# A decoder step in one kernel: the order in which ScalarE and VectorE split the weights of the first layer's first projection

**Trace summary.** The page is one execution under the profiler, slowest core; times in us unless marked ns, Lnnn a source line. Parts: engine busy times, 40 slices in busy tenths (PEclk is TensorE's granted clock), DMA queues, the critical chain, the costliest instruction groups (busy, mean ns, idle before and its releaser), DMA issues.

```text
span 1031.2 us, 25089 instructions
## 1 busy us (share of the span) xinstructions
PE 1014.5 (98%) x10837; PEld 810.9 (79%) x10837; DVE 555.7 (54%) x980; ACT 385.5 (37%) x580; POOL 102.2 (10%) x123
## 2 busy tenths in 40 slices
PE   8899999999999999999999999999999999999996
PEld 8899999799999999999999888445544654554454
DVE  6899765588666655677977455213310331231144
ACT  6786452365555444357645145100100010010003
POOL 4113120020000001101312112000000000000000
PEclk9999999999999999999999999999999999999999
DMA  9545769756555653454668968799999999999997
GB/s 342 177 158 193 260 269 383 317 176 204 169 197 167 243 200 124 139 199 137 228 218 354 387 266 336 285 426 373 398 372 395 352 400 395 384 374 369 396 376 310
DMA packets 37808, 295.20 MB, mean 286 GB/s; under 512 B 4464, under 2 KB 4720, under 8 KB 9040
## 3 DMA queue, kind: packets, MB, share of 16 engines
q1 hardware_dynamic: 35504, 284.54, 73.0%
q0 software_dynamic: 2208, 9.23, 2.8%
HBM read 287.14 MB, written 6.58 MB: 285 GB/s over the span
## 4 chain that ended last, share of the span: by engine, by line
PE 91%; DVE 3%; ACT 2%; issue 1%; POOL 0%; POOLq 0%; DVEq 0%; ACTq 0%
PE ps L2137 33%; PE ps L1686 16%; PE ps L1687 16%; PE ps L1688 16%; PE ps L1939 1%; PE ps L1973 1%; PE ps L1959 1%; PE ps L1913 1%; PE ps L2173 1%; PE ps L2149 1%; PE ps L1831 1%; DVE wlo L1063 1%; ACT whi L663 1%; PE ps L2083 0%; PE ps L1949 0%
## 5 line engine op out<-in xcount | busy, mean ns | idle before, releaser
L1063 DVE TENSOR_TENSOR wlo<-raw,whi 128x1024 fp32r<-128x1024 f32 (+1 forms) x178 | 235.8, 1342 | 80.0 <-ACT whi L663 79.8
L1686 PE MATMUL ps<-a_hi,whi 128*128 128x264 f32 x928 | 266.6, 287 | 4.2 <-DVE wlo L1063 2.8
L1687 PE MATMUL ps<-a_lo,whi 128*128 128x264 f32 x928 | 263.8, 284 | 0.0
L1688 PE MATMUL ps<-a_hi,wlo 128*128 128x264 f32 x928 | 263.7, 284 | 0.0
L663 ACT ACTIVATE whi<-raw 128x1024 fp32r<-128x1024 f32 (+1 forms) x178 | 190.5, 1083 | 134.1 <-PE ps L1688 125.8
L1686 PEld LDWEIGHTS ps<-a_hi,whi 128*128 128x128 f32 x928 | 175.6, 189 | 6.5 <-DVE wlo L1063 3.1
L1687 PEld LDWEIGHTS ps<-a_lo,whi 128*128 128x128 f32 x928 | 175.5, 189 | 0.3
L1688 PEld LDWEIGHTS ps<-a_hi,wlo 128*128 128x128 f32 x928 | 174.8, 188 | 0.0
L2137 PE MATMUL ps<-raw,xg 128*32 128x352 f32 x1536 | 116.6, 460 | 0.0
L2137 PE MATMUL ps<-wide,xg 128*32 128x352 f32 x1536 | 115.1, 459 | 0.0
L2137 PEld LDWEIGHTS ps<-wide,xg 128*32 128x32 f32 x1536 | 50.2, 110 | 63.4 <-issue 63.4
(11 more groups left out here) (320 smaller groups left out, 1558.1 us busy)
## 6 DMA issues: line engine op xcount, KB each, us to landing
raw<-dense_in_dram SPq DMA_DIRECT2D x58, 1024.0 KB, 5.0
raw<-moe_in_dram SPq DMA_DIRECT2D x36, 1408.0 KB, 9.6
wide<-moe_in_dram SPq DMA_DIRECT2D x36, 1408.0 KB, 10.4
raw<-gu_in_dram SPq DMA_DIRECT2D x22, 1024.0 KB, 4.8
raw<-moe_in_dram SPq DMA_DIRECT2D x12, 1536.0 KB, 8.8
wide<-moe_in_dram SPq DMA_DIRECT2D x12, 1536.0 KB, 9.4
raw<-cache_in_dram SPq DMA_DIRECT2D x12, 1024.0 KB, 8.4
wcache<-cache_in_dram SPq DMA_DIRECT2D x12, 1024.0 KB, 7.1
```

Of the source, the lines that this page charges most:

```text
L1063: dve.tensor_tensor(wlo[m % 4][:, 0:w], raw[:, k % RAWS, c:c + w], whi[m % 4][:, 0:w].bitcast(f32), ALU.subtract).then_inc(lo_done, 1)
L1686: pe.matmul(out, w_hi, m_hi_, start=first, stop=False)
L1687: pe.matmul(out, w_hi, m_lo_, start=False, stop=False)
L1688: return pe.matmul(out, w_lo, m_hi_, start=False, stop=last)
```

**Old kernel.**

| what | value |
|---|---|
| median of three runs | 1032.88 us (1032.79 to 1035.61) |
| profiled execution, its own time | 1033.01 us |
| its span in the profile | 1031.2 us |
| PE busy | 1014.5 us, 98% |
| DVE, ACT, POOL busy | 555.7, 385.5, 102.2 us |
| first projection, blocks 0 to 9 | about 7 to 77 us of the span |

**Task.**

```
h = RMSNorm(x);  z = h @ w_in                 # 1024 -> 2560: [B | C | x_conv | x_lru | gate]
yA = B * dwconv3(C * x_conv)                  # short convolution, 512 channels
xc = dwconv4(x_lru) + b                       # second convolution, 512 channels
r, i = sigmoid(xc @ w_a + b_a), sigmoid(xc @ w_x + b_x)          # 8 blocks of 64
a = exp(-8 r softplus(-lambda)); u = sqrt(1 - a^2) * i * xc
h_t = a_t h_(t-1) + u_t;  yB = h * gelu(gate)
x += [RMSNorm(yA) | RMSNorm(yB)] @ w_mix_out
k, v = RMSNorm(mem) @ w_k, RMSNorm(mem) @ w_v # prompt memory, 256 rows
```

**Patch.** In the first layer both halves of the coming block are now split one behind the other on ACT, ahead of the step's other work, and on DVE the second half's low part comes right behind the emptying of the block, ahead of the step's other work. The second layer keeps its order.

```diff
-            def step(off, k, body=None, split=True):
+            def step(off, k, body=None, split=True, weights_first=False):
                 if split:
                     hi(off, k + 2, 0)
+                if split and weights_first:
+                    hi(off, k + 2, 1)
                 if body:
                     body()
-                if split:
+                if split and not weights_first:
                     hi(off, k + 2, 1)
...
-                    step(0, IN + j, do.get(j), split=l or j)
+                    step(0, IN + j, do.get(j), split=l or j, weights_first=l == 0)
...
                 read().then_inc(evac, 1)
+                if split and weights_first:
+                    lo(off, k + 2, 1)
                 if extra:
                     dve.wait_ge(evac, off + (k + 1))
                     extra()
                 if late:
                     lo(off, k + 2, 0)
-                if split:
+                if split and not weights_first:
                     lo(off, k + 2, 1)
...
-                         split=l or j)
+                         split=l or j, weights_first=l == 0)
```

More of the change, by code:

```diff
@@ L1068, in banks, with step @@
                 return ps[:, b:b + 2, 0:w]
-            def step(off, k, read, extra=None, first=None, split=True, late=False):
+            def step(off, k, read, extra=None, first=None, split=True, late=False, weights_first=False):
                 if first:
```

**Estimate beforehand.** PE was taken as the bound, busy 1014.5 of 1031.2 us, so every added gap is paid. Terms -4.64 + 0.7 + 1.8 + 3.5 + 2.3 + 1.64 = +5.3 on 1033.01 gave 1038.3 us, range 1035.4 to 1040.6.

**After the run.** The kernel now needs 0.73% more time.

The changed kernel took 1040.92 us (median of four runs, 1040.62 to 1041.27) against 1032.97 for the kernel before: 1.0073 times as long, interval 1.0056 to 1.0089. The profiled execution took 1040.73 us, 7.7 more than the one before, with a span of 1038.9. PE's busy time hardly rose, from 1014.5 to 1016.8 us; the rest went into gaps.

A forecast was written before the change was run, and what follows sets the result against it.

The forecast's parts named there:

- stall and its slow stretch go: First layer's first projection, second half of block 3: PE's 2.84 us wait for VectorE's low part and the slow half disappear, -4.64 us.
- block 4 waits for the emptying: Start of block 4: PE waits for DVE's emptying of block 2, 34.2 instead of 33.50, +0.7 us.
- first price: First gate, step 4: ACT's root for the memory's norm comes late behind a split awaiting block 4's end, +1.8 us.
- second price: Third gate, step 5: ACT's sigmoids come late behind a split awaiting block 5's end, +3.5 us.
- R: The end of block 7 on PE's timeline, 65.34 before the change; the third price is counted from it.
- third price: Fourth value block, from step 7: ACT's decay moves behind block 7's end, so DVE's low part comes late, +2.3 us.
- The clock term: Third gate: the 3.5 us wait brings one slow stretch, +1.64 us; nothing charged for waits of 1.8 and 2.3.
- Rival 3: Every new wait slows the clock: 1.64 us each also behind 1.8 and 2.3, 1041.6 us (1039.9 with one); chance 0.17.
- rival 1: No slow stretch behind the new waits, 1036.7 us; chance 0.22.
- Rival 4: Fourth value block: the decay's delay is caught up, 2.3 goes: 1036.0 us with the slow stretch, 1034.4 without; chance 0.11.
- Rival 2: DVE bounds the stage, new PE waits total under 4.6 us and the change wins: 1028.4 to 1031.9 us; chance 0.03.
- Rival 5: Block 3's second half: the old stall stays, 4.64 is not won but the prices come, over 1041 us; chance 0.02.

**Why the prediction was right, step by step, and what was mis-sized.**

The forecast of 1038.3 us lies 2.6 under the median, and the median 0.3 above 1040.6, where the prediction's range ends (as a ratio to the kernel before beside it, 1.0073, it lies on that end). The sign, the four waits and what PE waits for in each came as written; the places where the clock fell did not. By its steps, from the shifts of PE's rows:

| step | forecast | measured |
|---|---|---|
| stall and its slow stretch go, block 4 waits for the emptying | -4.64 + 0.7 = -3.94 | -3.45 |
| first price, first gates (`rt`) | +1.8 | +1.90 |
| second price, third gate (`ig`) | +3.5 | +3.56 |
| to R | 0 | +0.10 |
| third price, fourth value block (`wlo`) | +2.3 | +2.59 |
| slow clock behind a new wait | +1.64 | +1.57 |
| slow clock in the router stage | not foreseen | +1.44 |
| sum | +5.3 | +7.7 |

A step is measured as the growth of the shift, so it is more than the wait that the profile prints: by 0.25 at both gates (1.90 and 3.56 against waits of 1.65 and 3.31).

*The clock term is the one that was mis-sized.* Its step read "the 3.5 us wait is longer, so I charge it the same once". In the profiled execution that wait had no slow stretch; the wait of 2.43, to which nothing was charged, had one of 1.57, so the amount fitted by a swap of places, which is luck. The router's 1.44 came on top, 1.44 of the 2.4 us that the sum lacks. The three executions of the changed kernel show that the place is not fixed: over all kernels a wait of 2.4 us or more lowered the clock in 10 of 13 cases. Behind the two long waits together the three lost 1.57, 1.41 + 1.56 = 2.97 and 2.68 us, 2.4 on average. A charge of the slow stretch times that share for both, 2 x 0.77 x 1.6 = 2.5 us, an estimate after the fact, would have been the better term. Rival 3 (a fall behind every new wait) is wrong for the 1.65 us wait in all its five profiles, and rival 1 (none) for all three executions of the changed kernel. With the rule of the Trainium skill that the prediction weighed (TensorE: Matmul & The Clock Gate, section "HAM oscillation — how this bites in real kernels") the long waits agree as a frequent outcome (10 of 13), not a certain one, and those of up to 1.65 us do not (0 of 18). The same page, section "What's actually happening", says that the window over which the chip judges activity runs free of the kernel; that would make the falls differ between executions as they do, but no run here shows the window.

The router's fall stood in 8 of 12 profiles: in all three of the changed kernel and in neither of the two of the kernel before, but also in a kernel with the gates' waits gone and in the one with step 1 alone. Instructions there are the same in all of them. PE stands still for part of 642 to 644 us (busy 1.30 of 2.00) a few us ahead of the fall, but as much so in the kernel before (1.32 of 2.00 in 636 to 638), which has none. Why it comes in one program more than in another stays open.

*Block 4 waited 1.06 instead of 0.7.* The step said that the taps "end at 32.33 as before". They ended at 32.81: the moved low part held up a sum of POOL, and POOL's last two sums held up two taps. The rows overlap to a few hundredths; no run took POOL's sums away, so this is read and not tested.

*First and second price* are right in place, cause and size, and the runs show it: the new order on ACT alone has both, on DVE alone neither, and step 5 put back alone takes the second.

*Third price:* right in size (2.43 for 2.3) and, in the changed kernel, in its path: DVE's low half behind the decay starts at 75.49, which is R + 8.04 for the R + 8.1 of the working, after 3.24 us of standing for ACT's high half. But ACT's decay is not what the price hangs on alone. With the decay left in its old place the wait is no smaller, 3.12 and 3.28 us, since DVE then waits for the high half in step 7. Rival 4, that DVE catches the delay up, falls with the 2.43.

*Rival 2* (the change wins since DVE is the bound) falls: the stall is gone with its slow stretch, and PE then waited 8.45 us in new places, more than the 4.6 that it allowed. *Rival 5* (the stall stays) falls for this kernel; the run with ScalarE alone, which keeps the stall, shows about what it would have been, 1042.04.

**What to carry to other kernels.**

A split that overwrites a buffer still being read makes its engine wait, and on an engine that works in order it takes everything behind it along: before moving it ahead, look at what stands behind and when that is needed. Move an order only at the step where the profile shows the stall: one of nine steps brought the whole gain here (1032.0 against 1033.4), and the other eight together cost some 9 us. Steps 4 and 5 on ACT were shown to cost, and the waits put the third price on step 7; steps 3, 6, 8 and 9 were not run by themselves. And charge a long wait of PE with a share of a slow stretch, not with a certain one.

**What the runs showed of the hardware that was not expected.**

- The clock's falls differ between executions of one program: with the same waits within 0.02 us, three executions fell in two, three and two places (the end of the program left out, where PE has no work any more and the clock falls in all twelve profiles). The kernel before spread from 1031.06 us at a mean granted clock of 0.998 to 1037.2 at 0.993.
- The clock also falls where PE waits for nothing long: in the router stage, at 646 to 650 us, to 0.53 and 0.61, while PE is busy for 2.00 of 2.00 us in each row; the nearest row in which it stands still for a while is 642 to 644 us.
- VectorE and GpSimd hold each other up by whole instructions: a low part of 1.21 us took 3.19 beside POOL's multiplication of 2.41, and ended 1.08 us behind it (54.98 and 53.90); a tap on 8 columns took 0.70 for 0.21.
